# Own-token units and values as plain float32 matmuls in two 64-column tiles of one bank

**Trace summary.** How to read it: one execution, slowest core, us unless ns; L and a number is a source line. 1 busy time by engine, 2 the same in 40 slices (tenths; PEclk the granted TensorE clock), 3 DMA queues, 4 the chain that set the end, 5 groups by cost and what they waited for, 6 DMA issues and landing times.

```text
span 683.2 us, 10761 instructions; the slowest of 8 cores (675.1 to 683.2 us)
## 1 busy us (share of the span) xinstructions
PE 630.6 (92%) x3181; PEld 480.0 (70%) x3181; DVE 564.5 (83%) x734; ACT 470.6 (69%) x595; POOL 12.7 (2%) x27
## 2 busy tenths in 40 slices
PE   2999999999999999999999987999788999997993
PEld 1777778777887887887878855888688744554451
DVE  2979999989979889879788675778889998979645
ACT  3979968768577777776775654767667856748452
POOL 1000000000000000000000000000000000000001
PEclk9999999999999999999999999999979999999998
DMA  8998999876886885985977605999999999999981
GB/s 220 330 289 240 313 333 331 243 223 199 262 257 216 262 275 169 295 292 188 298 232 219 205 1 162 322 313 290 317 306 308 340 310 330 339 309 340 335 277 31
DMA packets 52824, 179.68 MB, mean 263 GB/s; under 512 B 6096, under 2 KB 6096, under 8 KB 52704
## 3 DMA queue, kind: packets, MB, share of 16 engines
q1 hardware_dynamic: 51296, 174.11, 79.7%
q0 software_dynamic: 1472, 4.88, 2.9%
HBM read 177.40 MB, written 1.57 MB: 262 GB/s over the span
## 4 chain that ended last, share of the span: by engine, by line
PE 75%; DVE 10%; issue 6%; ACT 5%; DMA 3%; SPq 0%; ACTq 0%; DVEq 0%; POOL 0%; POOLq 0%
PE ps L1166 13%; PE ps L1167 11%; PE ps L1182 10%; PE ps L1183 10%; PE ps L1184 10%; PE ps L1173 6%; PE ps L1214 3%; DVE w_hl L742 3%; ACT w_hl L509 3%; PE ps L1201 2%; PE ps L1202 2%; PE ps L1203 2%; DMA x_in<-x_feat 2%; DVE mix_hl L960 1%; DMA w_raw<-weights 1%
## 5 line engine op out<-in xcount | busy, mean ns | idle before, releaser
L742 DVE TENSOR_TENSOR w_hl<-w_raw,w_hl 128x1024 fp32r<-128x1024 f32 (+1 forms) x258 | 297.4, 1182 | 28.6 <-ACT w_hl L509 27.8
L509 ACT ACTIVATE w_hl<-w_raw 128x1024 fp32r<-128x1024 f32 (+1 forms) x258 | 254.3, 1023 | 45.7 <-PE ps L1184 25.1
L1182 PE MATMUL ps<-h_hl,w_hl 128*128 128x512 f32 (+1 forms) x384 | 141.0, 367 | 15.9 <-DVE w_hl L742 12.6
L1183 PE MATMUL ps<-h_hl,w_hl 128*128 128x512 f32 (+1 forms) x384 | 137.7, 359 | 0.0
L1184 PE MATMUL ps<-h_hl,w_hl 128*128 128x512 f32 (+1 forms) x384 | 137.5, 358 | 0.0
L1166 PE MATMUL ps<-w_hl,h_hl 128*128 128x512 f32 x256 | 103.7, 405 | 2.0 <-DVE w_hl L742 1.8
L1167 PE MATMUL ps<-w_hl,h_hl 128*128 128x512 f32 x256 | 101.2, 395 | 0.0
L1182 PEld LDWEIGHTS ps<-h_hl,w_hl 128*128 128x128 f32 x384 | 73.4, 191 | 33.3 <-issue 22.8
L1183 PEld LDWEIGHTS ps<-h_hl,w_hl 128*128 128x128 f32 x384 | 73.7, 192 | 11.1 <-issue 1.0
L1184 PEld LDWEIGHTS ps<-h_hl,w_hl 128*128 128x128 f32 x384 | 73.6, 192 | 10.6
L1166 PEld LDWEIGHTS ps<-w_hl,h_hl 128*128 128x128 f32 x256 | 48.6, 190 | 15.3 <-issue 4.9
(11 more groups left out here) (217 smaller groups left out, 866.3 us busy)
## 6 DMA issues: line engine op xcount, KB each, us to landing
w_raw<-weights SPq DMA_DIRECT2D x255, 512.0 KB, 7.7
spare<-weights SPq DMA_DIRECT2D x49, 512.0 KB, 18.3
x_in<-x_feat SPq DMA_DIRECT2D x7, 512.0 KB, 15.3
w_raw<-x_tok SPq DMA_DIRECT2D x12, 256.0 KB, 9.5
spare<-x_col SPq DMA_DIRECT2D x12, 256.0 KB, 9.4
early<-weights SPq DMA_DIRECT2D x4, 512.0 KB, 12.6
both<-bias POOLq DMA_DIRECT2D x8, 128.0 KB, 4.1
merge_dram<-tmp_both POOLq DMA_DIRECT2D x4, 256.0 KB, 6.0
```

Source lines behind the costliest of these rows:

```text
L509: A(high(u), raw(u), ACT.Copy).then_inc(s["hi_done"], 1)
L742: TT(low(u), raw(u), high(u).bitcast(F32), ALU.subtract).then_inc(s["lo_done"], 1)
L1182: MM(out_ps, hi(u, c), h_hl[:, kk, 0, tok], start=kk == 0, stop=False)
L1183: MM(out_ps, hi(u, c), h_low_tiles(kk)[:, tok.start // OWN:, :], start=False, stop=False)
```

**Old kernel.**

| | before |
|---|---|
| median of 3 runs | 682.64 us (682.17 to 683.29) |
| profiled execution, span | 683.2 us (cores 675.1 to 683.2) |
| PE / DVE / ACT busy | 630.6 / 564.5 / 470.6 us |
| bytes moved | 179.68 MB, mean 263 GB/s |
| L742, low parts on DVE | 258 x 1182 ns + 49 x 1038 ns |
| L509, high parts on ACT | 258 x 1023 ns + 49 x 911 ns |

**Computes.**

```python
h = _rms(x, norm_g[i])                     # x: 512 tokens x 2048
u = h @ w_in[i]
(hq, hi, hf_fwd, hf_bwd, hgate, nq, nk, nv, ngate, m_a, m_b) = jnp.split(u, _SPLITS, axis=-1)
oa = _hgrn2_bidir(hq, hi, hf_fwd, hf_bwd, lower[i, 0], lower[i, 1])   # gated linear recurrence, 8 heads, both directions
oa = _rms(oa, hgrn_onorm[i]).reshape(B, S, HG_W).astype(x.dtype)
ya = (oa * jax.nn.silu(hgate)) @ w_branch_a[i]
q = _rms(nq.reshape(B, S, NA_HEADS, NA_HD), na_qnorm[i])
k = _rms(nk.reshape(B, S, NA_HEADS, NA_HD), na_knorm[i])
v = nv.reshape(B, S, NA_HEADS, NA_HD)
ob = _neighbourhood_attention(q, k, v, na_rpb[i])                     # 8 heads, window of 8 rows x 16
yb = (ob * jax.nn.silu(ngate)) @ w_branch_b[i]
y = jax.nn.sigmoid(m_a) * ya + jax.nn.sigmoid(m_b) * yb
x = x + y @ w_out[i]
g = jax.nn.sigmoid(_rms(x, ple_norm[i]) @ w_ple_gate[i])
x = x + (p[i] @ w_ple[i]) * g
```

**Modification.** All own units and the value units are multiplied in plain float32, with no high and low parts. The 1024 columns of a group are laid out as two halves of 512: the first half lands in partitions 0 to 63 of one bank, the second in partitions 64 to 127 of the same bank. Element-wise work on a group then covers 128 partitions x 512 in place of 64 x 1024, and the folds are gone. Only gate, key and mix tiles (80 units) are still split. The number of spare weight buffers goes from 13 and 4 early ones to 21, nine of which open when the last gate or key tile is done.

```diff
-SPARE = (4, 2, 3, 2, 2)
+SPARE = (9, 3, 3, 4, 2)
...
-PLAIN = [unit[0] == "own" and unit[1] >= G_A and 0 < unit[2] < (H if unit[1] < G_OUT else KT) - 1 and unit[2] % 8 in (PLAIN_AB if unit[1] < G_OUT else PLAIN_OUT if unit[1] < G_GATE else PLAIN_GATE)
-         for unit in PLAN]
+SPLIT_KINDS = ("z", "key", "x")
+PLAIN = [unit[0] not in SPLIT_KINDS for unit in PLAN]
...
-SPARE_FROM = (POS["x", 0, KT - 1], POS["x", 1, KT - 1], POS["x", 0, KT - 4], POS["x", 0, 0] - 1, POS["x", 1, 0])
+SPARE_FROM = (max(n for n, unit in enumerate(PLAN) if unit[0] in ("z", "key")), POS["x", 0, 2], POS["x", 0, 2], POS["x", 0, KT - 1], POS["x", 1, KT - 1])
...
             def own_unit(u, g, side, first, last):
                 for c in range(2):
-                    o = ps[:, BANKS[g][c], :]
-                    MM(o, side, hi(u, halves(c)), start=first, stop=False)
-                    mm = MM(o, side, lo(u, halves(c)), start=False, stop=last)
+                    mm = MM(ps[c * OWN:(c + 1) * OWN, BANKS[g], :], side, raw(u)[:, halves(c)], start=first, stop=last)
                 mm.then_inc(s["unit_done"], 1)
-            def plain_unit(u, g, side, last):
-                for c in range(2):
-                    mm = MM(ps[0:OWN, BANKS[g][c], :], side, raw(u)[:, halves(c)], start=False, stop=last)
-                mm.then_inc(s["unit_done"], 1)
...
             def values(u, b, k):
-                for h in range(H):
-                    c = slice(h * P, (h + 1) * P)
-                    if b and k == 0 and h % 2 == 0:
-                        pe.wait_ge(s["val_added"], h + 2)
-                    o = ps[:, VALUE_BANKS[h // 2], (h % 2) * 2 * P:(h % 2 + 1) * 2 * P].rearrange("p (n c) -> p n c", c=P)
-                    first, second = RAW_BUF[u], RAW + (ORDER[u] - 1) % HIGH
-                    mm = MM(o, mix_hl[:, k % 2, h], w_hl[:, first:second + 1:second - first, c], start=k == 0 and h % 2 == 0,
-                            stop=k == KT - 1 and h % 2 == 1, skip_group_check=True)
+                for j in range(H // 2):
+                    for c in range(2):
+                        h = H // 2 * c + j
+                        mm = MM(ps[c * OWN:(c + 1) * OWN, VALUE_BANK[b], j * P:(j + 1) * P], mix_t[:, k % 2, h], raw(u)[:, h * P:(h + 1) * P],
+                                start=k == 0 and j == 0, stop=k == KT - 1 and j == H // 2 - 1, skip_group_check=True)
                 mm.then_inc(s["unit_done"], 1)
...
-                for k in range(GW // P):
-                    mm = nc.tensor.transpose(ps[:, bk, k * OWN:(k + 1) * OWN], src[:, k * P:(k + 1) * P], ident[0:OWN, 0:OWN])
+                for j in range(H // 2):
+                    mm = nc.tensor.transpose(ps[:, bk, j * P:(j + 1) * P], src[:, j * P:(j + 1) * P], ident[:, :])
...
-                A(mix_hl[:, k % 2, :, 0, :], turned(MIX_BANK[k % 2]), ACT.Copy, scale=norm_col(k)).then_inc(s["mix_hi"], 1)
+                A(mix_t[:, k % 2], turned(MIX_BANK[k % 2]), ACT.Copy, scale=norm_col(k)).then_inc(s["mix_done"], 1)
...
-            def mix_low(b, k):
-                dve.wait_ge(s["mix_hi"], KT * b + k + 1)
-                STT(mix_hl[:, k % 2, :, 1, :], turned(MIX_BANK[k % 2]), norm_col(k),
-                    mix_hl[:, k % 2, :, 0, :].bitcast(F32), ALU.mult, ALU.subtract).then_inc(s["mix_lo"], 1)
...
+                act.wait_ge(s["tok_ready"], 1)
...
+                A(g_tmp[:, :], ps[:, BANKS[g], :], ACT.Sigmoid, scale=rstd_own[:, :]).then_inc(s["gate_sig"], 1)
...
-                TT(x2[:, o], x2[:, o], g_sum[:, :], ALU.add).then_inc(s["x2_ready"], 1)
+                TT(x2[:, hf, :], ps[:, BANKS[G_OUT + hf], :], x2[:, hf, :], ALU.add).then_inc(s["x2_ready"], 1)
```

More of the change, by code:

```diff
@@ L159 @@
 )
[L160 to L166, removed]
-PLAIN = [unit[0] == "own" and unit[1] >= G_A and 0 < unit[2] < (H if unit[1] < G_OUT else KT) - 1 and unit[2] % 8 in (PLAIN_AB if unit[1] < G_OUT else PLAIN_OUT if unit[1] < G_GATE else PLAIN_GATE)
-         for unit in PLAN]
+OWN_AT = [LAST[g] + (3, 3, 4)[min(g, 2)] for g in range(G_PLE)]
+SPLIT_KINDS = ("z", "key", "x")
+PLAIN = [unit[0] not in SPLIT_KINDS for unit in PLAN]
 ORDER = np.cumsum([not p for p in PLAIN]).tolist()
@@ L171 @@
 WEIGHTS = np.cumsum([unit[0] != "x" for unit in PLAN]).tolist()
-EARLY = {POS["own", G_B, k]: POS["x", 0, 2 + 2 * k] for k in range(4)}
-SPARE_FROM = (POS["x", 0, KT - 1], POS["x", 1, KT - 1], POS["x", 0, KT - 4], POS["x", 0, 0] - 1, POS["x", 1, 0])
+SPARE_FROM = (max(n for n, unit in enumerate(PLAN) if unit[0] in ("z", "key")), POS["x", 0, 2], POS["x", 0, 2], POS["x", 0, KT - 1], POS["x", 1, KT - 1])
 def raw_plan():
-    free = {b: b - RAW for b in range(RAW)}
-    spare = [n for n, count in enumerate(SPARE) for _ in range(count)]
-    buffers, uses, before, count = [], [], [], [0] * (RAW + len(spare))
+    free = {b: b - RAW for b in range(RAW)} | dict(enumerate((n for n, count in zip(SPARE_FROM, SPARE, strict=True) for _ in range(count)), RAW))
+    buffers, uses, before, count = [], [], [], [0] * (RAW + sum(SPARE))
     for u in range(N_UNITS):
[L186 to L196, removed]
+        b = min(free, key=lambda b: (free[b], b))
         buffers.append(b)
@@ L205 @@
 RAW_BUF, RAW_USE, RAW_BEFORE = raw_plan()
-COPY_VALUES = (4, 4)
-SUM_VALUES = (5, 8)
-NORM_VALUES = (5, 6, 10, 15, 18)
+NORM_VALUES = (3, 3, 4)
 TURN_VALUES = (9, 10)
-COPY_O = (12, 15)
-MIX_AT = (4, 4)
+COPY_O = (12, 12)
+MIX_AT = 4
 ATT_HALVES = (4, 10)
@@ L217 @@
 RESIDUAL_AT = (2, 3, 3, 11, 12)
-BANKS = ({g: (0, 1) for g in range(G_PLE)} | {g: (5, 7) for g in (G_PLE, G_PLE1, G_A1)} | {g: (2, 3) for g in (G_A, G_B, G_OUT1)}
-         | {g: (4, 5) for g in (G_B1, G_GATE)} | {g: (6, 7) for g in (G_OUT, G_GATE1)})
+BANKS = {g: g % 2 for g in range(G_PLE)} | {G_PLE: 5, G_PLE1: 7, G_A: 0, G_A1: 1, G_B: 2, G_B1: 3, G_OUT: 4, G_OUT1: 5, G_GATE: 6, G_GATE1: 7}
 Z_BANK, K_BANK, SCORE_BANK, INNER_BANK, TURN_BANK = (2, 3), 4, 5, 6, 7
 MIX_BANK = (2, 3)
-VALUE_BANKS = (4, 0, 1, 6)
+VALUE_BANK = (4, 6)
+O_BANK = (7, 5)
+ROOT_BANK = 2
 V_NORM, V_PLE, V_ONORM, V_QN, V_KN, V_LB, V_EPS = 0, KT, 2 * KT, 2 * KT + 1, 2 * KT + 2, 2 * KT + 3, 2 * KT + 3 + 2 * H
@@ L274, in build_program @@
         w_hl = sb("w_hl", [P, RAW + HIGH, GW], F32R)
[L276 to L279, removed]
+        g_tmp = sb("g_tmp", [P, 512])
+        g_sum = sb("g_sum", [P, 512])
         with ExitStack() as projecting:
@@ L286, in build_program @@
         with ExitStack() as loaded:
-            spare_2 = sb("spare_2", [P, SPARE[2], GW], F32, loaded)
-        spare_2_low = sb("spare_2_low", [P, SPARE[2], GW], F32R)
+            spare_1 = sb("spare_1", [P, SPARE[1], GW], F32, loaded)
+        spare_1_low = sb("spare_1_low", [P, SPARE[1], GW], F32R)
         with ExitStack() as start:
@@ L297, in build_program @@
             h_hl = sb("h_hl", [P, KT, 2, S], F32R, first)
+        with ExitStack() as loaded:
+            spare_0 = sb("spare_0", [P, SPARE[0], GW], F32, loaded)
+        spare_0_low = sb("spare_0_low", [P, SPARE[0], GW], F32R)
+        mix_t = sb("mix_t", [P, 2, H, OWN])
         with ExitStack() as mixing:
@@ L301, in build_program @@
         with ExitStack() as loaded:
[L302 to L308, removed]
             spare_3 = sb("spare_3", [P, SPARE[3], GW], F32, loaded)
         spare_3_low = sb("spare_3_low", [P, SPARE[3], GW], F32R)
[L311 to L317, removed]
+        with ExitStack() as loaded:
+            spare_4 = sb("spare_4", [P, SPARE[4], GW], F32, loaded)
+        spare_4_low = sb("spare_4_low", [P, SPARE[4], GW], F32R)
         with ExitStack() as start:
@@ L337, in build_program @@
             own_a = sb("own_a", [P, OWN], F32, heads)
+            att_h = sb("att_h", [P, 4, S], F32, heads)
+            att_n = sb("att_n", [P, 4, H, QW], F32, heads)
             k_t = sb("k_t", [P, S], F32, heads)
             k_sq = sb("k_sq", [P, S], F32, heads)
+            gate_h = sb("gate_h", [P, 512], F32, heads)
+            gate_n = sb("gate_n", [P, 512], F32, heads)
         with ExitStack() as loaded:
[L341 to L346, removed]
+            spare_2 = sb("spare_2", [P, SPARE[2], GW], F32, loaded)
+        spare_2_low = sb("spare_2_low", [P, SPARE[2], GW], F32R)
+        merge = sb("merge", [P, 4, 512])
+        part = sb("part", [P, 2, 512])
+        x2 = sb("x2", [P, 2, 512])
+        ple_w = sb("ple_w", [P, 2, 512])
         o_t = sb("o_t", [P, 2, H, OWN])
-        gate_h, gate_n = (both[0:OWN, n:n + 2].rearrange("p n c -> p (n c)") for n in (0, 2))
+        prob_col = both[0:OWN, 0]
         prob, k_rstd, b_in, rstd_col = (both[OWN:P, n] for n in range(4))
@@ L363, in build_program @@
             k_squared k_scaled ms_done k_log k_rstd_ready bias_in s_done s_scaled s_biased s_max s_exp
[L364 to L367, removed]
+            s_recip p_ready p_turned p_placed att_hi att_lo mix_done
+            ple_done oh_sq oh_ms oh_root oh_rinv oh_mul oh_gated on_gated o_turned o_copied
```

(162 more changed lines are left out.)

241 lines of the change are left out of this document (68 added, 173 removed).

**Predicted.** TensorE was to bound the kernel until the heads end, then the weight stream: full from 377 us, 72.6 MB at 325 GB/s (223 us) to 600, plus 8 us stalls and 8 us end, 616 us; range 600 to 645.

**Effect.** Run time went down by 4.6%.

The kernel after takes 651.4 us (median) against 683.0 us for the kernel before on the same chip: ratio 0.954, 95% interval 0.9524 to 0.9555, faster by 4.6%. On a second chip it was 653.6 against 684.0 us, ratio 0.9565 (0.9545 to 0.9585). The prediction said faster, 616 us, range 600 to 645; the time lies outside that range. On a third chip every kernel timed in rounds was granted a lower clock (the kernel before took 714.1 us there, and the kernel after took 696.7 us with the split work put back, 690.3 us with the buffers opened late and 672.7 us with a lighter stream), and these times are set against nothing here.

A forecast was written before the change was run, and what follows sets the result against it.

The forecast's parts named there:

- The two column tiles overlap, at 0.86 to 1.1 us a unit, likeliest 0.9: Own units on TensorE: two partition halves run at once, 0.86 to 1.1 us a unit, against 1.72 in one column tile.
- The heads gain perhaps 8 us of waits on the splits: Among the heads: 128 units cost TensorE nothing more, and perhaps 8 us of waits on splits go.
- Behind the heads the stream binds: After the heads: the weight stream, not TensorE, sets the time; 132 units and 32 mix loads, 77.6 MB, remain.
- TensorE's own sum: Behind the heads: 16 pairs of 3.6 us, 16 of 2.4 and 96 units of 0.9, less than the stream's time.
- The stream runs full from 377 us: Behind the heads: nine buffers opening at the last key tile let the stream run full from about 377 us.
- 72.6 MB are left to load from there: From 377 us: 77.6 MB less some 5 MB loaded ahead, at 325 GB/s 223 us, to 600 us.
- Stalls while the mixing lacks buffers, 8 us, and 8 us at the end: Added to the stream's 600 us: 8 us where buffers run short during mixing, 8 from last load to last store.
- The split work is mostly off the path: 230 units lose their splits: about 270 us of VectorE and 235 us of ScalarE work, mostly off the path.
- The strongest rival, no overlap of the two tiles and 790 us: 512-column streams do not overlap: heads 104 us longer, values some 25, about 790 us; no own chance, slower 0.08.

**Why the prediction was right in its direction and too low by 35 us.**

The main cause of the measured gain, 683.0 to 651.4 us: behind the heads (the stage of gate and key tiles) both kernels load some 78 MB of weights at 318 to 319 GB/s, and the change lets that stream run again 19 us earlier (at 397 us in place of 416) and leaves 12 us less behind the last load (7.8 us in place of 20.2). With the spare buffers opened late again, and nothing else, the kernel took 663.0 us against 653.6; with the high and low splits made again, 664.8; with both, 673.3 against 683.9 of the kernel before. So earlier buffers are worth 9.4 us, the element-wise work taken off 11.2, and the rest of the change (matmul form, no folds, 128-partition element-wise work) about 10, most of it behind the last load as far as the traces tell.

Point by point:

- **The two column tiles overlap, at 0.86 to 1.1 us a unit, likeliest 0.9: right.** Three units took 2.73 us. With both halves of a unit put in the same partition half, one unit took 1.87 us and the kernel 807.4 us (one execution). This is what makes the change possible, not what makes it fast: a unit took TensorE 0.91 us split and takes 0.91 us now. The Trainium skill, TensorEngine Tiling (Array Packing), section Key Properties, says that different tiles can run their weight loads and matmuls in parallel; this trace agrees, for float32 streams of 512 columns with 64 stationary columns each, 0.91 us with overlap and 1.87 us without.
- **The heads gain perhaps 8 us of waits on the splits: right in size, less so in its reason.** The last gate or key tile starts at 393.6 us in place of 400.8, 7.2 us earlier. With the splits made again it starts only 3.1 us later, so some 4 us come from the rest of the change.
- **Behind the heads the stream binds: right for the kernel after.** Its last 64 units took 99 us at 331 to 333 GB/s, and taking 3.9 MB out of them, with no other change, took 9.0 us off. They took 98 us in the kernel before too, but there TensorE waited for no load behind 541 us, so that equal time does not show an equal limit. TensorE's own sum was judged a little low (3.97 and 2.65 us a mix and value pair, where 3.6 and 2.4 were predicted), and is still less than the stream's.
- **The stream runs full from 377 us: wrong, and the first step that failed.** It moved 93 GB/s from 377 to 397 us. The nine new buffers open when the last gate or key tile is done, about 394.5 us; from 388 us until then no load was issued, as all 12 ring buffers held tiles that TensorE had yet to use (between 377 and 397 us the load queue waited 18.2 us for TensorE). The prediction put the start at about the time when the queue runs dry, not at the time when a buffer comes free. That is 20 us.
- **72.6 MB are left to load from there: wrong, the second step.** From 397 us until the loads ended 77.9 MB were moved. The prediction took off 5 MB as loaded ahead, though it had already let the stream run from 377 us; even at 397 us only about 2.1 of the 77.6 MB had landed. And it left out 2.2 MB on other queues, the merge gates, the own tokens and the like. 5.3 MB at 325 GB/s are 16.3 us.
- **Stalls while the mixing lacks buffers, 8 us, and 8 us at the end: about right.** From 440 to 480 us the stream falls to 269 GB/s, as TensorE frees one buffer at a time; 64 GB/s under 333 over 40 us is 2.6 MB or 7.7 us. The end was 7.8 us.
- **The sum, corrected:** 397 + 77.9 MB / 319 GB/s (244.3 us) + 7.8 = 649.1 us, the span of the profiled execution. The predicted one was 377 + 231 + 8 = 616.
- **The split work is mostly off the path: right.** 230 units of it, 260 us of VectorE time, cost 11.2 us when put back, 8 of them by the start of the mixing: 3 among the heads, 2 in a longer wait for VectorE ahead of the last head's fold (2.8 in place of 0.8 us), and 3 by a lower granted clock behind that wait (0.54 in place of 1.00).
- **The strongest rival, no overlap of the two tiles and 790 us:** the two tiles do overlap, but the price of the rival was well judged: 807.4 us with the overlap taken away. Its stated terms, 104 us among the heads and 25 for the values, bring 616 to 745 us only; the other 45 us were not put down.

Left open: what shortens the end. With the splits and the late buffers put back it was still 10.0 us in place of the 20.2 of the kernel before; how that divides between the matmul form (30 plain units took 1.72 us each before), the folds and the element-wise chain behind the last unit, no run took apart.

**What to carry to other kernels.**

A stage bound by loads ends at the moment when its stream starts, plus its bytes over the rate, plus the chain behind the last load. Take the start from when a buffer comes free, which is when its last reader is done, count loads made ahead only once, and look at what the engines still have to do when the last load has landed. When work comes off engines that wait behind a stream, look for the gain where those engines set when the stream may run; elsewhere the wait only changes its name.

**What the runs showed that was not expected.**

- Lost load time is paid far from where it is lost: with late buffers the first projection unit, at 522 us, came 0.8 us later, and the gate stage, at 607 us, 10 us later. Weights in hand hide it for over 100 us.
- Taking more than half of VectorE's and ScalarE's work away (564.5 to 238.6 us and 470.6 to 229.4 us busy) left the float32r matmuls as they were: 0.22 to 0.23 us apart in both kernels.
- With the splits made again, a wait of 2.8 us ahead of the last head's fold was followed by 6.5 us at a mean granted clock of 0.54; the lower clock cost about 3 us, more than the 2 us by which the wait had grown.
- A value unit in plain float32, 16 instructions of 128 columns in alternating tiles, took 1.02 us, where half of a serial 1.72 us would be 0.86; the mix and value pair of the first branch took 3.97 us from start to start. The chain of the kernel after:

```profile
414.70 1.02 PE ps L1063 x16
418.67 1.02 PE ps L1063 x16
422.64 1.02 PE ps L1063 x16
```
